# A four-layer block stack on one core: the first MLP up tile on x that is not yet normed

**Profiler page.** How to read it: one execution, slowest core, us unless ns; L and a number is a source line. 1 busy time by engine, 2 the same in 40 slices (tenths; PEclk the granted TensorE clock), 3 DMA queues, 4 the chain that set the end, 5 groups by cost and what they waited for, 6 DMA issues and landing times.

```text
span 3700.6 us, 45082 instructions
## 1 busy us (share of the span) xinstructions
PE 3493.6 (94%) x17188; PEld 2741.7 (74%) x17188; DVE 2112.1 (57%) x2805; ACT 1190.5 (32%) x1448; POOL 246.5 (7%) x278
## 2 busy tenths in 40 slices
PE   7998998999998998999996999989998999999999
PEld 3786867888886776678885477778886567777887
DVE  6456547656657465566666555256666565354443
ACT  2235433122113255332223333332222343333222
POOL 0000100001000001000000000001100000000000
PEclk9999999999999999999998999999999999999999
DMA  8221202322321222034441021225443111222222
GB/s 338 81 76 52 72 1 92 114 102 91 125 102 64 78 75 78 15 138 169 160 159 59 24 75 48 89 91 194 159 159 114 49 52 57 80 99 84 101 92 102
DMA packets 52539, 361.67 MB, mean 98 GB/s; under 512 B 5992, under 2 KB 6632, under 8 KB 11056
## 3 DMA queue, kind: packets, MB, share of 16 engines
q1 hardware_dynamic: 36032, 259.01, 19.7%
q10 hardware_dynamic: 16368, 100.73, 7.4%
HBM read 357.40 MB, written 2.32 MB: 97 GB/s over the span
## 4 chain that ended last, share of the span: by engine, by line
PE 64%; issue 19%; DVE 11%; ACT 4%; DMA 0%; POOL 0%; DVEq 0%; POOLq 0%; ACTq 0%
PE pair L506 29%; PE pair L946 10%; PE pair L518 3%; PE pair L527 3%; PE pair L640 3%; PE pair L1019 2%; PE pair L539 2%; DVE arena L1987 2%; DVE w_lo L1927 1%; PE pair L868 1%; ACT w_hi L1306 1%; DVE x L1943 1%; PE pair L779 1%; PE pair L1089 1%; PE pair L843 1%
## 5 line engine op out<-in xcount | busy, mean ns | idle before, releaser
L1927 DVE TENSOR_TENSOR w_lo<-raw,w_hi 128x2048 fp32r<-128x2048 f32 x223 | 510.9, 2291 | 252.3 <-ACT w_hi L1306 246.6
L1306 ACT ACTIVATE w_hi<-raw 128x2048 fp32r<-128x2048 f32 x223 | 425.3, 1907 | 635.5 <-PE pair L506 579.7
L506 PE MATMUL pair<-h_hi,w_hi 128*128 128x512 f32 (+2 forms) x1760 | 576.2, 367 | 4.6 <-DVEq L1909 2.7
L506 PE MATMUL pair<-h_hi,w_lo 128*128 128x512 f32 (+2 forms) x1760 | 574.4, 366 | 0.0
L506 PE MATMUL pair<-h_lo,w_hi 128*128 128x512 f32 (+2 forms) x1760 | 572.8, 365 | 0.0
L506 PE MATMUL pair<-u_hi,w_hi 128*128 128x512 f32 (+3 forms) x1152 | 382.8, 368 | 12.6 <-DVE x L1943 5.9
L506 PE MATMUL pair<-u_hi,w_lo 128*128 128x512 f32 (+3 forms) x1152 | 382.0, 368 | 0.0
L1987 DVE SCALAR_TENSOR_TENSOR arena<-arena,cact 128x256 f32<-128x256 f32 x756 | 370.6, 513 | 19.5
L506 PE MATMUL pair<-u_lo,w_hi 128*128 128x512 f32 (+3 forms) x1152 | 381.2, 367 | 0.0
L2091 DVE TENSOR_TENSOR u_lo<-arena,u_hi 128x512 fp32r<-128x512 f32 (+1 forms) x128 | 97.1, 759 | 469.9 <-POOL arena L2584 452.5
L1943 DVE SCALAR_TENSOR_TENSOR x<-pair,mod,x 128x512 f32<-128x512 f32 (+1 forms) x408 | 267.5, 688 | 159.1 <-PE pair L506 136.1
(11 more groups left out here) (310 smaller groups left out, 4948.9 us busy)
## 6 DMA issues: line engine op xcount, KB each, us to landing
raw<-in_wt_dram SPq DMA_DIRECT2D x224, 1024.0 KB, 4.8
arena<-in_modw_dram ACTq DMA_DIRECT2D x78, 1024.0 KB, 5.0
arena<-in_modw_dram SPq DMA_DIRECT2D x18, 1024.0 KB, 7.1
arena<-negm_rows_dram ACTq DMA_DIRECT2D x16, 384.0 KB, 4.3
arena<-in_fconst_dram ACTq DMA_DIRECT2D x2, 2688.0 KB, 9.2
x<-in_xt_dram SPq DMA_DIRECT2D x1, 3072.0 KB, 16.4
arena<-in_brope_dram ACTq DMA_DIRECT2D x4, 640.0 KB, 3.9
out_dram<-x SPq DMA_DIRECT2D x1, 2048.0 KB, 7.2
```

The lines of the kernel that those rows point to most:

```text
L506: mm = pe.matmul(pp[p][0:m, lo:hi], a[0:rows, k * width + c0:k * width + c0 + m], b[0:rows, k, lo:hi], start=(k == 0 and i == 0), stop=(k ...
L1306: act.activation(w_hi[slot][:], raw[slot][:], ACT.Copy).then_inc(w_hi_done, 1)
L1927: dve.tensor_tensor(w_lo[slot][:], raw[slot][:], w_hi[slot][:].bitcast(F32), ALU.subtract)\
```

**Timings so far.**

| what | value |
|---|---|
| time, median of 3 runs | 3708.64 us (3708.56 to 3713.67) |
| the profiled execution's own time / its span | 3702.44 us / 3700.6 us |
| PE busy | 3493.6 us (94%) |
| DVE busy | 2112.1 us (57%) |
| ACT busy | 1190.5 us (32%) |
| POOL busy | 246.5 us (7%) |
| PE waits for the first normed chunk and the like (line 518, released by h_lo) | 32.8 us, 11 times |
| mean granted TensorE clock | 0.97 |

**Reference program.**

```python
def rmsnorm(x, g):
    xf = x.astype(jnp.float32)
    y = xf * lax.rsqrt(jnp.mean(xf * xf, axis=-1, keepdims=True) + EPS)
    return (y * g.astype(jnp.float32)).astype(x.dtype)

def modulate(h, shift, scale):
    return h * (1 + scale) + shift

def sqrelu_mlp(h, w_up, w_down):
    return jnp.square(jax.nn.relu(h @ w_up)) @ w_down

x = x + ga1 * (jnp.concatenate([y_f, y_m, y_a], axis=-1) @ w_out[l])
x = x + ga2 * sqrelu_mlp(modulate(rmsnorm(x, g_norm2[l]), sh2, sc2), w_up[l], w_down[l])
```

**Modification.** For each MLP norm the scaled but not yet normed chunk (x times gain) is split within the output projection, and the first up tile multiplies those raw chunks. The sum of squares is computed on TensorE behind the second raw chunk. The root per token multiplies the tile's two results on VectorE, and the shift's part of the product (shift times the tile) is a sum of small matmuls that ScalarE adds as a bias in the ReLU. The second up tile uses normed chunks as before, now with a wait per chunk, and its weight split stands ahead of the root. The barrier of these norms is gone. In the gates the output projection's eight jobs rotate the PSUM pairs from pair 0, where they began at pair 2.

```diff
+            def shift_products(w, p, k):
+                for c in range(2):
+                    cols = slice(k * 256 + c * P, k * 256 + (c + 1) * P)
+                    pe.matmul(pp[p][:, 4 * c:4 * c + 4], w[0][:, cols], shift[:, k, :], start=(k == c == 0), stop=False,
+                              skip_group_check=True)
+                    mm = pe.matmul(pp[p][:, 4 * c:4 * c + 2], w[1][:, cols], shift[:, k, 0:2], start=False,
+                                   stop=(k == KC - 1), skip_group_check=True)
+                return mm
+
+            def raw_first_jobs(w, outs, n, spread, sum_pair, shift_pair, signals):
+                for k in range(KC):
+                    pe.wait_ge(x_split, t.next(x_split))
...
+                    mm.then_inc(raw_used, 1)
+                    if k == 1:
+                        pe.wait_ge(dve_pe, t.next(dve_pe))
+                        take_pair(sum_pair)
+                        for a, b in segments(n):
+                            pe.matmul(pp[sum_pair][:, a:b], ones[:], n_acc[:, a:b], start=True, stop=False)
+                        pe.wait_ge(last_sq, t.next(last_sq))
+                        for a, b in segments(n):
+                            mm = pe.matmul(pp[sum_pair][:, a:b], ones[:], n_sq[1][:, a:b], start=False, stop=True)
+                        mm.then_inc(job_act, 1)
+                    if k == 2:
+                        take_pair(shift_pair)
+                        for before in range(2):
+                            shift_products(w, shift_pair, before)
+                    if k > 1:
+                        mm = shift_products(w, shift_pair, k)
+                mm.then_inc(signals[1], 1)
...
-                        first_jobs(w, (pp[0], pp[1]), n, (job_act, tile_used))
+                        raw_first_jobs(w, (pp[0], pp[1]), n, layer > 1, 2, 3, (job_dve, tile_used))
                         continue
                     for c in range(2):
-                        feature_job(w, KC, P, c * P, P, 256, H, n, (2 * half + c) % 3, tile_used if c else job_act)
+                        feature_job(w, KC, P, c * P, P, 256, H, n, (2 * half + c) % 3, tile_used if c else job_act,
+                                    h_wait if first_group and c == 0 else None)
...
-                take_pair(2)
-                take_pair(3)
-                first_jobs(tile(), (pp[2], pp[3]), S, (job_dve, tile_used))
+                take_pair(0)
+                take_pair(1)
+                first_jobs(tile(), (pp[0], pp[1]), S, (job_dve, tile_used))
...
-                        feature_job(w, KC, P, c * P, P, 256, H, S, (2 * i + c + 2) % 4, tile_used if c else job_dve)
+                        feature_job(w, KC, P, c * P, P, 256, H, S, (2 * i + c) % 4, tile_used if c else job_dve)
...
+            def raw_high(j, n, which, spread):
+                for v, a, b, s in raw_pieces(u6_hi, h_hi, j, n, spread):
+                    ins = act.activation(v, x[:, j, a:b], ACT.Copy, scale=gain[:, which, j, s:s + 1])
+                ins.then_inc(act_dve, 1)
+
+            def raw_norm(n, which, spread, sum_pair):
+                split()
+                job()
...
+            def raw_low(j, n, which, spread):
+                heard()
...
+                    ins = dve.scalar_tensor_tensor(v, x[:, j, a:b], gain[:, which, j, s:s + 1], h, ALU.mult, ALU.subtract)
+                ins.then_inc(x_split, 1)
+
+            def raw_residual(j, n, p, which, spread):
+                residual(j, n, p, 0, squares=True)
+                if j == 0:
+                    shift_low(which)
+                else:
+                    raw_low(j - 1, n, which, spread)
+                if j == KC - 1:
+                    raw_low(j, n, which, spread)
...
+            def raw_norm(n, which):
+                split()
+                heard()
+                chunks(n, which)
+
+            def first_hidden(n, shift_pair):
+                job()
+                finish(dve.tensor_tensor(m_r[0][:, 0:n], pp[0][:, 0:n], n_r[:, 0:n], ALU.mult), pair_free[0])
+                job(last=True)
+                both = pp[shift_pair][:, 0:8].rearrange("p (c h s) -> p c s h", c=2, h=2)
+                finish(dve.tensor_reduce(bias, both, AX.X, ALU.add), pair_free[shift_pair], dve_act)
+                finish(dve.tensor_tensor(m_r[1][:, 0:n], pp[1][:, 0:n], n_r[:, 0:n], ALU.mult), pair_free[1], dve_act)
```

More of the change, by code:

```diff
@@ L43 @@
 ARENA = 15360
-N_PHASES = 1 + 2 * 5 + 1 + 2 * 2 + 1
+N_PHASES = 1 + 2 * 4 + 1 + 2 * 1 + 1
 F32 = mybir.dt.float32
@@ L127, in program @@
         mxg = sb("mxg", [P, 32])
+        shift = sb("shift", [P, KC, 4], F32R)
         pp = [ctx.enter_context(nc.psum_tensor(f"pair{i}", [P, PAIR_COLS], F32)) for i in range(4)]
@@ L195, in program @@
         h_ready = sem("h_chunk_ready")
+        x_split = sem("raw_chunk_split")
+        raw_used = sem("raw_chunk_used")
         gates_in = sem("gates_in_sbuf")
@@ L329, in program @@
         g_mx = mxg[:].rearrange("p (a b) -> p a b", b=8)
+        shift32 = shift[:].bitcast(F32)
+        bias = small[:, 68:72].rearrange("p (a b) -> p a b", b=2)
         cvec = small[:, 0:64].rearrange("p (a b c) -> p a b c", b=KC, c=2)
@@ L385, in halves, with raw_pieces @@
             return v.rearrange("p (a b) -> p a b", b=256)
+        def raw_pieces(t6, th, j, n, spread):
+            if not spread:
+                return [(th[:, j, a:b], a, b, s) for s, (a, b) in enumerate(segments(n))]
+            if j < 6:
+                return [(t6[:, j, :], 0, S, 0)]
+            return [(th[:, 2 * (j - 6) + i, S:T_ALL], 256 * i, 256 * i + 256, 0) for i in range(2)]
         block = ctx.enter_context(nc.Block())
@@ new lines, in raw_first_jobs @@
+            def raw_first_jobs(w, outs, n, spread, sum_pair, shift_pair, signals):
+                for k in range(KC):
+                    pe.wait_ge(x_split, t.next(x_split))
+                    his, los = (raw_pieces(t6, th, k, n, spread) for t6, th in ((u6_hi, h_hi), (u6_lo, h_lo)))
+                    for c, out in enumerate(outs):
+                        for i, (a, r) in enumerate(((w[0], his), (w[0], los), (w[1], his))):
+                            for m, (v, lo, hi, _) in enumerate(r):
+                                first = k == 0 and i == 0
+                                mm = pe.matmul(out[:, lo:hi], a[:, k * 256 + c * P:k * 256 + (c + 1) * P], v,
+                                               start=first,
+                                               stop=(k == KC - 1 and i == 2 and (not spread or m == len(r) - 1)))
+                        if k == KC - 1 and c == 0:
+                            mm.then_inc(signals[0], 1)
+                    mm.then_inc(raw_used, 1)
[15 more added lines that the diff above has]
+                mm.then_inc(signals[1], 1)
@@ L1264, in _ @@
                 mla(n)
-                norm(n)
                 mlp(n, layer)
@@ L1272, in _ @@
                 gates()
-                norm(S)
                 mlp(S, layer)
@@ L1375, in square, with shift_high @@
                 act.activation(n_sq[j % 2][:, 0:n], x[:, j, 0:n], ACT.Square).then_inc(act_dve if j < KC - 1 else last_sq, 1)
+            def shift_high(which):
+                act.activation(shift[:, :, 0:2], mod[:, 24 * which:24 * which + 8, :], ACT.Copy).then_inc(act_dve, 1)
+            def raw_high(j, n, which, spread):
[5 more added lines that the diff above has]
+                job()
+                finish(act.activation(n_r[:, 0:n], pp[sum_pair][:, 0:n], ACT.Ln, bias=eps[:, 0:1], scale=1.0 / D),
+                       pair_free[sum_pair])
+                act.activation(n_r[:, 0:n], n_r[:, 0:n], ACT.Exp, scale=-0.5).then_inc(act_dve, 1)
+                for j in range(KC):
+                    act.wait_ge(dve_act, t.next(dve_act))
+                    act.wait_ge(raw_used, t.next(raw_used))
+                    for s, (a, b) in enumerate(segments(n)):
+                        ins = act.activation(h_hi[:, j, a:b], n_t[j % 4][:, a:b], ACT.Identity,
+                                             bias=mod[:, 24 * which + j, s:s + 1])
+                    ins.then_inc(act_dve, 1)
             def norm(n, which=None, fresh=False, early=None):
@@ L1402, in load_ring, with group @@
                     load_mod(layer + 1, mod_ring, i, s)
-                def group(i, last):
+                def group(i, last, first=False):
                     def load(s):
@@ L1408, in group @@
                     for half in range(2):
+                        if first and half == 0:
+                            for c in range(2):
+                                act.wait_ge(dve_act, t.next(dve_act))
+                                act.wait_ge(hid_full, t.next(hid_full))
+                                for s, (a, b) in enumerate(segments(n)):
+                                    ins = act.activation(m_r[c][:, a:b], m_r[c][:, a:b], ACT.Relu, bias=bias[:, c, s:s + 1])
+                                finish(ins)
```

(46 more changed lines are left out.)

**Estimate beforehand.** VectorE's chain was taken to bound layers 0 to 2. Gains of about 1, 0.3, 0.8 and 1.7 us (layers 0 to 3), less about 0.8 of clock, made 3 us: 3705.6 us, range 3694 to 3714.

**After the run.** The edit hardly moved the run time (+0.31%).

The changed kernel takes 3714.75 us (median of 17 runs) beside 3704.55 us for the kernel before (17 runs on the same chips). The ratio is 1.0031, 95% interval 1.0022 to 1.0040: slower by 11.5 us (0.0031 x 3704.55), between 8.2 and 14.8. One of the 17 runs, at a mean granted clock of 0.47, took 8988.58 us, and the ratio leaves it out.

What follows compares the result with a forecast made beforehand.

Steps and rivals of the forecast that it cites:

- the gates were to lose 8.0 and 0.8 of clock: Gates of layers 3 and 2: 4.5 and about 3.5 us lost waiting for pairs; about 0.8 of clock after new stalls.
- the 0.8 and 1.7 that the forecast left them: Norms of layers 2 and 3: forecast gains of 0.8 and 1.7 us in the sum over layers.
- The raw tile fills the hole, about 6 us a norm for TensorE alone.: All four MLP norms: 9.6 us hole and 2 us clock return, less about 2 us sums and 3.7 us shift products.
- The mix's first output tile waits for VectorE to free pair 1: 4.5 and 3.5 us.: Gates layers: the tile takes pairs 0 and 1, free only after VectorE's last mix product; 4.5 us layer 3, about 3.5 layer 2.
- About 0.8 us of clock behind the new stalls.: After the new stalls: about 0.8 us of clock, subtracted from the summed gains of all four layers.
- The clock that comes back in the norms: First up tile behind the norm's waits, partly at half clock (442 ns a matmul against 389): 2 us of clock return.
- VectorE's raw splits in the output projections of layers 0 and 1 bring the root of the mean square about 3 us later.: Output projection, layers 0 and 1: layer 1's eight residuals go from 1.8 to about 2.6 us each; root about 3 us later.
- VectorE's chain behind the root shortens by 3 to 4 us, so layers 0 and 1 still gain 1.0 and 0.3.: Norms: VectorE's chain shortens only 3 to 4 us, second tile's split moved ahead of root; layer 0 gains about 1, layer 1 0.3.
- the same wait, 3.5 us, had been foreseen in kind: Layer 2, behind the norm: VectorE folds modulation weights for 4.6 us before writing the third u_lo, which the down tile needs.

**Why the prediction was wrong.**

The forecast was 3 us faster, no measurable change, within 3694 to 3714 us; the kernel became 11.5 us slower. The main cause is the order of the PSUM pairs in the two gates layers: with that order alone put into the kernel before, it took 13.3 us more (ratio 1.0036, 1.0021 to 1.0051), and with it alone undone in the changed kernel, the time was 2.6 us under that of the kernel before, some 14 us less than with it. The rest nearly cancels: layers 0 and 1 lose (8.1 us more with the change in those layers alone), and the norms of layers 2 and 3 gain (3.6 and 6.1 us by the traces). 13.3 + 8.1 - 9.7 is 11.7.

The largest part of the forecast's miss, though, lies in layers 0 and 1. By the traces of before and after, these gained 1.3 us in the forecast and lost 6.7 (a miss of 8.0); the gates were to lose 8.0 and 0.8 of clock and lost 13.2 (4.4); the norms of layers 2 and 3 were to gain 10.5 (the 0.8 and 1.7 that the forecast left them, and the 8.0 it had taken off) and gained 9.7 (0.8). The other 2 us lie between these stages.

- *The raw tile fills the hole, about 6 us a norm for TensorE alone.* Right. In layer 3 no wait is left between the projection and the down tile, and the stretch is 6.1 us shorter. The sums' records last 0.59 us each, against 0.70 before, and the 32 small products for the shift cost 0.11 to 0.12 us each (start to start), as estimated.
- *The mix's first output tile waits for VectorE to free pair 1: 4.5 and 3.5 us.* The mechanism was right, the term somewhat small. In layer 3 the wait grew from 0.8 to 5.4 us, by 4.6. In layer 2 it is 5.4 as well; the trace before shows none there, because the mix's last tile ran at a granted clock of 0.50 for some 3 us (2424.2 to 2427.2), so that TensorE came 1.6 us later. Against that late start the release of the pair lies 3.75 us behind, near the 3.5 that was put down. With the order undone the wait is 0.8 in both layers.
- *About 0.8 us of clock behind the new stalls.* This term was the most mis-sized. TensorE idled 5.4 us, then ran about 5 us at a granted clock of 0.50, the 1.2 GHz level, and the tile took 13.4 us for 11.0: 2.4 us in each gates layer, and 2.0 and 1.6 more behind the new waits in layers 0 and 1, about 8.4 in all. The two gates cost 13.2 us by the traces, about 4.6 + 2.4 each less the 0.8 that layer 2 had already lost before, where 8.8 had been put down. The clock that comes back in the norms had been counted in full (2 us each); the same price had not been charged where the change opens a hole of the same size.
- *VectorE's raw splits in the output projections of layers 0 and 1 bring the root of the mean square about 3 us later.* Right in layer 1 (3.3 us, counted from the stage's start), too little in layer 0 (4.3 us).
- *VectorE's chain behind the root shortens by 3 to 4 us, so layers 0 and 1 still gain 1.0 and 0.3.* This step failed in its sign. Counted from the root, the third u_lo (the low part of the third hidden chunk, which VectorE writes and the down tile needs) came only 1.4 us sooner in layer 0 and 1.8 in layer 1, less than the root had lost. TensorE, now early at the down tile, waited 5.0 and 3.5 us for it, and the low clock behind these waits cost 2.0 and 1.6 more. The stages became 3.6 and 3.1 us longer. That VectorE's fold of the next layer's modulation weights ahead of u_lo is the binding piece is shown: with one of its eight steps left (and so part of the modulation left out), all these waits were gone and the kernel was about 17 us faster than the changed one. In layer 2 the same wait, 3.5 us, had been foreseen in kind; its norm gained 3.6 us where 4.3 had been put down.

What the chain lost again in layer 0 can be read from the fold's first step. VectorE's timeline and GpSimd's, the kernel before:

```profile
624.76 2.28 DVE L1927 TENSOR_TENSOR w_lo<-raw,w_hi 128x2048 fp32r<-128x2048 f32 x1
626.96 0.61 DVE L1985 TENSOR_SCALAR arena<-arena,cact 128x256 f32<-128x256 f32 x2
...
629.27 1.47 POOL L2584 TENSOR_TENSOR arena<-arena 128x768 f32<-128x768 f32 x1 [5.50 <-ACT u_hi L1416]
```

and the kernel after:

```profile
626.86 2.28 DVE L2023 TENSOR_TENSOR w_lo<-raw,w_hi 128x2048 fp32r<-128x2048 f32 x1
629.06 1.82 DVE L2103 TENSOR_SCALAR arena<-arena,cact 128x256 f32<-128x256 f32 x2
...
627.36 3.10 POOL L2722 TENSOR_TENSOR arena<-arena 128x768 f32<-128x768 f32 x1 [1.49 <-ACT u_hi L1506]
```

The second up tile's first result comes sooner now and VectorE's split of the down tile later, so GpSimd's multiply starts 0.5 us into the split, and no longer 2.2 us behind its end. It lasts 3.10 us instead of 1.47, to 630.46, and VectorE's next step, 0.61 us before, lasts 1.82 and ends 0.4 us after GpSimd does. That is 1.2 us of the chain. The Trainium skill, SBUF — State Buffer, section "SBUF: two separate sides", says that VectorE and GpSimd share one pair of ports under an exclusive lock, held for a whole instruction, and that a VectorE operation with two SBUF inputs, or one in a 2-port mode, contends for it. The trace agrees: GpSimd's 3.10 us is the rest of the split (1.78 us, to 629.14) and then 1.32 us, near its own 1.47. The step behind it reads one SBUF tensor and a scalar per partition; no row shows in which mode it ran. No run here took this contention away, so its share is read, not shown by experiment.

**What to carry to other kernels.**

A buffer rotation is part of a change's critical path: when a stage takes its buffers in another order, look up in the trace when the last reader of each ends and when the writer wants it, at the joint ahead of the stage too. Charge every new hole of TensorE with its wait and with the low clock behind it, at the price that the same trace shows for an old hole (in the kernel before, the first up tile behind layer 3's norm took 12.8 us for 11.0; the new hole cost 2.4). Holes that are alike need not cost alike: behind 3.5 us of waiting, layer 1 lost 1.6 us and layer 2 nothing. Where TensorE is brought forward, ask which queue feeds it next: the gain ends at the first result that another engine, busy with deferrable work in front of it, has yet to write.

No run has the raw tile in layers 2 and 3 alone with the old order of pairs. By the gains of their norms, 3.6 and 6.1 us, it would take some 10 us off the kernel before; that is an estimate.

**What was not expected of the hardware.**

The clock's price at one joint is nearly half of the wait's: 5.4 us without a product, then about 5 us at the 0.50 level, 2.4 us lost in a tile of 11.0 us, alike in the changed kernel and in the kernel with the rotation alone. At the down tile, 3.5 us of waiting were followed by some 3 us at the 0.50 level in layer 1 and by a clock of 1.00 in layer 2; why is open. And GpSimd's multiply, once it began within VectorE's split and not behind it, went from 1.47 to 3.10 us and drew VectorE's next instruction from 0.61 to 1.82.
